# Sample-group attention: queries stationary with streamed keys, and value products in four column groups

### Which function is being tuned?

```python
def nsa_sample(...):                      # DEC_BATCH = 8, 8 query heads on 2 KV heads of 64, PAST_LEN = 2048
    kc = compress(full_rows(pool_kc, kcr), ...)          # 127 compressed keys for each sample and KV head
    vc = compress(full_rows(pool_vc, vcr), ...)
    o_cmp, p_grp = cmp_attend(q, kc, vc, q_pos)
    tok = block_tokens(select_blocks(p_grp, q_pos, PAST_LEN + Q))   # best 16 blocks of 64 tokens
    kg, vg = gather_paged(pool_ks, ...), gather_paged(pool_vs, ...)
    o_sel = gathered_attend(q, kg, vg, tok, q_pos)       # softmax(q k) v over the selected tokens
    o_win = band_attend(q, kw, vw, ...)                  # the same over the last 512
    return combine_branches(a_gate, o_cmp, o_sel, o_win), ...
```

### Which lines change?

Key scores: the queries of four samples (32 columns) become the stationary operand, and four pages of keys, 512 columns, stream past in each of four products, one for each group of 32 columns of the array. The scores then lie with queries on partitions; ScalarE copies them to SBUF, and TensorE transposes them back, five 128x128 blocks for each sample. VectorE takes the 8 columns of the sample from the result. Window scores go the same way.

Value products: the 16 pages of a sample go round four column groups, each with 32 query columns (those of four samples) as weights and its own 32 partitions of PSUM; a product with a constant of ones folds the four partial sums and takes the 8 rows that belong to the sample. All eight samples have value buffers of their own, the last two in the space of the normalised input, and are taken in the order 6, 7, 0 to 5. The value pages come from two queues instead of three.

```diff
+    c["fold"] = (p[:, None] % 32 == np.arange(32)[None, :]) * 1.0
...
-        QD = take(NS * 8).rearrange("p (b h) -> p b h", b=NS)
+        QDr = take(NS * 8)
+        QD = QDr.rearrange("p (b h) -> p b h", b=NS)
+        RAW, RAWw = rs[:, 0:512], gst[:, 0:128]
...
-        NV = 6
         VP = [PG[i // 3].rearrange("p g k n -> p (g k n)")[:, i % 3 * 2048:(i % 3 + 1) * 2048].rearrange("p (g f) -> p g f", g=NPAGE)
-              for i in range(NV)]
+              for i in range(6)] + [xn[:, i * 2048:(i + 1) * 2048].rearrange("p (g f) -> p g f", g=NPAGE) for i in range(2)]
+        VORDER = (6, 7, 0, 1, 2, 3, 4, 5)
+        LAST_GATE = max(f for f, (kind, _) in enumerate(FILL_ITEMS) if kind == "gate")
...
-            if b < NV:
+            if b < 6:
                 queue.wait_ge(*at("s_sc_ps", NS - 2 + b // 3))
             else:
-                queue.wait_ge(*at("s_pv", b - NV))
-            for pg in (range(0, 6), range(6, 11), range(11, NPAGE))[lane]:
-                queue.dma_start(VP[b % NV][:, pg], io["pages_v"][page(queue, b, pg)].rearrange("a p n -> p (a n)")).then_inc(
-                    *moved("pages_v", b, lane, lane=NV * lane + b % NV))
+                queue.wait_ge(*at("tile", start["fill"] + LAST_GATE))
+            for pg in range(lane, NPAGE, 2):
+                queue.dma_start(VP[b][:, pg], io["pages_v"][page(queue, b, pg)].rearrange("a p n -> p (a n)")).then_inc(
+                    *moved("pages_v", b, lane, lane=NS * lane + b))
...
-                        if b >= 1:
-                            pe.wait_ge(*at("s_scores", b - 1))
-                        for pg in range(NPAGE):
-                            ins = nc.tensor.matmul(PS[:, 2, pg * 8:pg * 8 + 8], p_[:, pg, 2, :], QD[:, b, :], start=True, stop=True)
-                        nc.tensor.matmul(PS[0:1, 2, 128:136], KV[:, 2, T + b:T + b + 1], QD[:, b, :], start=True, stop=True)
+                        four = QDr[:, b // 4 * 32:b // 4 * 32 + 32]
+                        for c in range(4):
+                            nc.tensor.matmul(PS[32 * c:32 * c + 32, 2, :], four, p_[:, 4 * c:4 * c + 4, 2, :], start=True, stop=True,
+                                             tile_position=(0, 32 * c))
                         pe.wait_ge(*at("win", b))
+                        if b >= 2:
+                            pe.wait_ge(*at("s_cmp_scores", b - 2))
                         for i in range(4):
-                            nc.tensor.matmul(PS[:, 2, 136 + i * 8:144 + i * 8], WIN[b % 2][:, i * 128:(i + 1) * 128], QD[:, b, :], start=True, stop=True)
-                        ins = nc.tensor.matmul(PS[0:1, 2, 168:176], KV[:, 4, T + b:T + b + 1], QD[:, b, :], start=True, stop=True)
+                            nc.tensor.matmul(PS[32 * i:32 * i + 32, 6, 128:256], four, WIN[b % 2][:, i * 128:(i + 1) * 128], start=True, stop=True,
+                                             tile_position=(0, 32 * i))
+                        nc.tensor.matmul(PS[0:1, 6, 16:24], KV[:, 2, T + b:T + b + 1], QD[:, b, :], start=True, stop=True)
+                        ins = nc.tensor.matmul(PS[0:1, 6, 24:32], KV[:, 4, T + b:T + b + 1], QD[:, b, :], start=True, stop=True)
                         ins.then_inc(*step("pe", "s_sc_ps", b))
...
+                    if b < NS:
+                        pe.wait_ge(*at("s_raw", b))
+                        nc.tensor.transpose(PS[:, 6, 256:384], RAWw, id128)
+                        for k in range(4):
+                            ins = nc.tensor.transpose(PS[:, 2, k * 128:(k + 1) * 128], RAW[:, k * 128:(k + 1) * 128], id128)
+                        ins.then_inc(*step("pe", "s_row_ps", b))
...
-                for b in range(NS):
-                    o = slice(b * 8, b * 8 + 8)
-                    out = PS[0:8, 6 + b // 4, b % 4 * 128:b % 4 * 128 + 128]
-                    for lane in range(3):
+                for b in VORDER:
+                    o = slice(b // 4 * 32, b // 4 * 32 + 32)
+                    out = [PS[32 * c:32 * c + 32, 6 + b // 4, b % 4 * 128:b % 4 * 128 + 128] for c in range(4)]
+                    for lane in range(2):
                         pe.wait_ge(*at("pages_v", b, lane))
                     pe.wait_ge(*at("windows_v", b))
                     for pg in range(NPAGE):
-                        nc.tensor.matmul(out, SC_[:, pg, o], VP[b % NV][:, pg, :], start=pg == 0, stop=False)
-                    nc.tensor.matmul(out, SC_[0:1, 16, o], ONEW[0:1, 0, b, :], start=False, stop=False)
+                        nc.tensor.matmul(out[pg % 4], SC_[:, pg, o], VP[b][:, pg, :], start=pg < 4, stop=False, tile_position=(0, 32 * (pg % 4)))
                     for i in range(4):
-                        nc.tensor.matmul(out, SC_[:, 17 + i, o], VPw[b][:, i, :], start=False, stop=False)
-                    nc.tensor.matmul(out, SC_[0:1, 21, o], ONEW[0:1, 1, b, :], start=False, stop=False)
-                    ins = nc.tensor.matmul(out, SC_[0:127, 22, o], VCs[0:127, b, :], start=False, stop=True)
+                        nc.tensor.matmul(out[i], SC_[:, 17 + i, o], VPw[b][:, i, :], start=False, stop=i == 3, tile_position=(0, 32 * i))
+                    nc.tensor.matmul(out[0], SC_[0:1, 16, o], ONEW[0:1, 0, b, :], start=False, stop=True, tile_position=(0, 0))
+                    nc.tensor.matmul(out[1], SC_[0:1, 21, o], ONEW[0:1, 1, b, :], start=False, stop=True, tile_position=(0, 32))
+                    ins = nc.tensor.matmul(out[2], SC_[0:127, 22, o], VCs[0:127, b, :], start=False, stop=True, tile_position=(0, 64))
                     ins.then_inc(*step("pe", "s_pv", b))
-                pe.wait_ge(*at("s_o"))
-                for b in range(NS):
-                    ins = nc.tensor.transpose(PS[:, 5, b * 8:b * 8 + 8], OH[0:8, b * 128:b * 128 + 128], id128[0:8, 0:8])
+                for x in range(2):
+                    pe.wait_ge(*at("s_o", x))
+                    for b in range(4 * x, 4 * x + 4):
+                        ins = nc.tensor.matmul(PS[:, 5, b * 8:b * 8 + 8], OH[:, b * 128:b * 128 + 128],
+                                               C("fold")[:, b % 4 * 8:b % 4 * 8 + 8], start=True, stop=True)
                 ins.then_inc(*step("pe", "s_o_ps"))
...
+                        act.wait_ge(*at("s_sc_ps", b))
+                        if b >= 1:
+                            act.wait_ge(*at("s_row_ps", b - 1))
+                        else:
+                            act.wait_ge(*at("gate_out", 23))
+                        nc.scalar.copy(RAW, PS[:, 2, :]).then_inc(*step("act"))
+                        nc.scalar.copy(RAWw, PS[:, 6, 128:256]).then_inc(*step("act", "s_raw", b))
...
-                    if br == "cmp":
-                        for b in range(3):
-                            value_pages(act, b, 2)
-                for b in range(3, NS):
-                    value_pages(act, b, 2)
...
+                        v.wait_ge(*at("s_row_ps", b))
+                        rows_ = PS[:, 2, :].rearrange("p (k c n) -> p k c n", k=4, c=4)[:, :, :, h:h + 8]
+                        nc.vector.tensor_scalar(SC_[:, 0:16, o].rearrange("p (c k) n -> p k c n", k=4), rows_, SCALE, None, ALU.mult).then_inc(*step("dve"))
+                        nc.vector.tensor_scalar(SC_[0:1, 16, o], PS[0:1, 6, 16:24], SCALE, None, ALU.mult).then_inc(*step("dve"))
+                        nc.vector.tensor_scalar(SC_[:, 17:21, o], v3(PS[:, 6, 256:384], 4)[:, :, h:h + 8], SCALE, None, ALU.mult).then_inc(*step("dve"))
+                        nc.vector.tensor_scalar(SC_[0:1, 21, o], PS[0:1, 6, 24:32], SCALE, None, ALU.mult).then_inc(*step("dve", "s_scores", b))
...
-                v.wait_ge(*at("s_pv", NS - 1))
-                nc.vector.tensor_copy(v3(OH[0:8, :], 2), PS[0:8, 6:8, :]).then_inc(*step("dve", "s_o"))
+                for x in range(2):
+                    v.wait_ge(*at("s_pv", VORDER[5 + 2 * x]))
+                    nc.vector.tensor_copy(OH[:, x * 512:(x + 1) * 512], PS[:, 6 + x, :]).then_inc(*step("dve", "s_o", x))
...
+                for b in VORDER[0:2]:
+                    value_pages(sp, b, 0)
                 for g in range(start["merge"], start["merge"] + RING):
                     weights_in(g)
-                for b in range(NS):
+                for b in VORDER[2:5]:
                     value_pages(sp, b, 0)
-                    if b == 0:
-                        sp.wait_ge(*at("qd"))
-                        sp.wait_ge(*at("s_kvc_ps", NS - 1))
-                    sp.dma_start(VPw[b], io["win_v"][:, b]).then_inc(*moved("windows_v", b, lane=b % NV))
+                sp.wait_ge(*at("qd"))
+                sp.wait_ge(*at("s_kvc_ps", NS - 1))
+                for b in VORDER[0:5]:
+                    sp.dma_start(VPw[b], io["win_v"][:, b]).then_inc(*moved("windows_v", b, lane=b))
+                for b in VORDER[5:]:
+                    value_pages(sp, b, 0)
+                    sp.dma_start(VPw[b], io["win_v"][:, b]).then_inc(*moved("windows_v", b, lane=b))
```

(9 more changed lines are left out.)

### Where does the old version spend its time?

The page is one execution under the profiler, slowest core; times in us unless marked ns, Lnnn a source line. Parts: engine busy times, 40 slices in busy tenths (PEclk is TensorE's granted clock), DMA queues, the critical chain, the costliest instruction groups (busy, mean ns, idle before and its releaser), DMA issues.

```text
span 1752.9 us, 26348 instructions
## 1 busy us (share of the span) xinstructions
PE 1571.8 (90%) x10933; PEld 1290.5 (74%) x10933; DVE 746.6 (43%) x1299; ACT 269.0 (15%) x521; POOL 100.1 (6%) x184
## 2 busy tenths in 40 slices
PE   4999899999999897889977899759988999999994
PEld 3887699987866686667654688646877888888883
DVE  4226774334555712434342100130227665456654
ACT  1014201110332102233332010100011000000001
POOL 0000000000000003000000222301000000000000
PEclk9999999999998988999898887759999999999997
DMA  4223210010230156612210456443321230312211
GB/s 154 73 82 87 75 32 28 29 50 28 85 105 24 60 195 152 122 61 85 70 52 19 139 192 197 128 122 109 140 96 49 97 144 9 135 49 97 84 61 49
DMA packets 67929, 156.14 MB, mean 89 GB/s; under 512 B 13425, under 2 KB 32946, under 8 KB 66498
## 3 DMA queue, kind: packets, MB, share of 16 engines
q1 hardware_dynamic: 42194, 97.01, 16.7%
q0 software_dynamic: 16400, 48.43, 9.0%
q10 hardware_dynamic: 9216, 9.02, 1.5%
HBM read 140.52 MB, written 18.04 MB: 90 GB/s over the span
## 4 chain that ended last, share of the span: by engine, by line
PE 83%; DVE 9%; ACT 4%; issue 2%; DMA 2%; POOL 0%; ACTq 0%; DVEq 0%; POOLq 0%
PE PS L2059 23%; PE PS L250 19%; PE PS L240 13%; PE PS L1681 4%; PE PS L1765 2%; PE PS L1709 2%; PE PS L1430 1%; PE PS L1405 1%; PE PS L1436 1%; PE PS L573 1%; PE PS L585 1%; PE PS L586 1%; ACT arena L1465 1%; DMA arena<-gate_rows 1%; PE PS L265 1%
## 5 line engine op out<-in xcount | busy, mean ns | idle before, releaser
L240 PE MATMUL PS<-xn,ring 128*128 128x260 f32 x1152 | 279.3, 397 | 18.5 <-DVE xn L332 5.8
L2059 PE MATMUL PS<-arena 128*128 128x260 f32 x1208 | 275.7, 382 | 0.0
L240 PEld LDWEIGHTS PS<-xn,ring 128*128 128x128 f32 x1152 | 222.5, 197 | 62.7 <-DVE xn L332 6.6
L2059 PEld LDWEIGHTS PS<-arena 128*128 128x128 f32 x1208 | 229.6, 190 | 35.4
L250 PE MATMUL PS<-xn,ring 128*128 128x260 f32 x928 | 206.0, 385 | 1.5 <-DVEq L259 1.5
L250 PEld LDWEIGHTS PS<-xn,ring 128*128 128x128 f32 x928 | 177.2, 191 | 29.0 <-DVEq L259 1.6
L250 PE MATMUL PS<-arena,ring 128*128 128x260 f32 x512 | 120.2, 397 | 2.2 <-DVE arena L1964 1.6
L250 PEld LDWEIGHTS PS<-arena,ring 128*128 128x128 f32 x512 | 100.9, 199 | 18.9 <-DVE arena L1964 2.0
L2059 PE MATMUL PS<-xn,arena 128*128 128x260 f32 x304 | 74.8, 390 | 8.1 <-DVE xn L2117 8.1
L1681 PE MATMUL PS<-arena 128*128 128x256 f32 x256 | 73.6, 457 | 2.4 <-DVE arena L1821 2.4
L2059 PEld LDWEIGHTS PS<-xn,arena 128*128 128x128 f32 x304 | 58.7, 194 | 18.4 <-issue 8.4
(11 more groups left out here) (466 smaller groups left out, 2140.3 us busy)
## 6 DMA issues: line engine op xcount, KB each, us to landing
ring<-in_w SPq DMA_DIRECT2D x73, 512.0 KB, 3.6
ring<-in_w_up SPq DMA_DIRECT2D x28, 512.0 KB, 4.3
arena<-in_pages SPq DMA_DIRECT2D x64, 192.0 KB, 3.8
arena<-in_pages POOLq DMA_DIRECT2D x64, 192.0 KB, 3.8
arena<-in_w_up SPq DMA_DIRECT2D x16, 512.0 KB, 4.3
gate_rows<-gst ACTq DMA_DIRECT2D x24, 260.0 KB, 3.9
arena<-gate_rows POOLq DMA_DIRECT2D x24, 260.0 KB, 3.3
ring<-in_w SPq DMA_DIRECT2D x24, 256.0 KB, 2.9
```

What stands on the lines that cost most here:

```text
L240: ins = nc.tensor.matmul(PS[:, 2 * bank + half, 0:HALF], weight(g, k), XN[:, k, half * HALF:(half + 1) * HALF], start=k == 0, stop=k == KT ...
L2059: ins = nc.tensor.matmul(product_ps(n, x), w[:, k * 128:(k + 1) * 128], src[:, k, :], start=k == 0, stop=k == kts - 1)
```

### How fast was the old version?

| | |
|---|---|
| median of 3 runs | 1763.02 us |
| the profiled execution, its own time | 1754.64 us |
| its span in the profile | 1752.9 us |
| mean granted TensorE clock | 0.927 |
| TensorE busy | 1571.8 us, 90% |
| VectorE busy | 746.6 us, 43% |
| ScalarE busy | 269.0 us, 15% |
| TensorE on the chain that ended last | 83% of the span |

### Faster or slower?

The kernel now needs 3.7% less time.

The changed kernel took a median of 1699.49 us (1695.85 to 1699.73, four runs) against 1762.6 us (1761.69 to 1764.18) for the kernel before: a ratio of 0.9632, 95% interval 0.9616 to 0.9649. The profiled execution took 1699.38 us, its span is 1697.7 us. In a later comparison it took 1695.94 us against 1757.72, a ratio of 0.9626 (0.9589 to 0.9662).

A forecast was written before the change was run, and what follows sets the result against it. TensorE was taken to bound the kernel in both changed places, the page loop and the value products. Savings of 26 us in the key rounds and 25 us in the value products sum to 51 us, giving 1712 us, range 1690 to 1738.

The forecast's parts named there:

- key term: In the page loop, new key and window scores save about 3.3 us a round, 26 us over eight rounds.
- value term: At the end of the sample group's path, value products fall from 44 us to 16 to 19, counted as 25 saved.
- That column groups overlap: In key scores and value products, the four column groups run side by side; the value floor is 29 ns a record.
- The round outside the compression products: In each page-loop round, 8.0 us pass outside compression and its shifted sums; about 3.3 us of a round is lost.
- a little: In the value products, GpSimd issues 64 pages at 1.15 us, 74 us, which may slightly hold the last samples.
- The way to a slower kernel: In the page loop, clock stays at 1.2 GHz, eight rounds lose 40 us, time about 1780 us; chance of slower 0.05.

### Why was the forecast right, and which terms were off?

The forecast was 1712 us, from 26 us saved in the key rounds and 25 in the value products; the kernel took 1699.49 us instead of 1762.6. The main cause is what was forecast: TensorE no longer spends the sample phase on products of eight columns, one after the other. From its first compression product to the merge phase the sample phase takes 167.5 us instead of 235.0. The page loop gives 46.8 us of that, the value products 20.6. That the total of 51 us came near the measured 63 is partly luck: the key term was 20.8 us too small, the value term 4.4 too large, and in the profiles the part ahead of the sample phase hid 11.4 us of the gain.

**That column groups overlap** was right, for both places. With all value products put through one group, a sample's sixteen pages take 3.50 us and the value stretch 46.95; with four groups the pages take 0.89 us (from 1142.08 to 1142.97) and a sample 1.77. This is 27 of the 29 us that the value part saves when its pages are there. The Trainium skill, "TensorEngine Tiling (Array Packing)", section "Performance Considerations", names the change of the key scores, swapping the streaming and the stationary operand and using four column tiles when one dimension is 32, and, without the swap, that of the value products. Its section "Overview" gives up to 4x for a dimension of at most 32, and the 3.9x on the value pages (3.50 against 0.89 us) agrees.

**The key term was sized too small: 26 us forecast, 46.8 measured.** Two steps of it failed.

- The round outside the compression products was forecast to lose 3.3 us; it lost 4.2, or 33.5 over the loop. The 3.3 is not added up there: scores and window took 5.8 us in the round it read, and 5.8 less the forecast's 2 for the new ones and 1 for the transposes is 2.8. The sum still counted these 2 us on the path. In the trace the scores run in the time in which ScalarE and VectorE make the next operand, and VectorE scales them only after that operand instead of before it.
- The clock was in the forecast only as a danger. It became a gain of 13.2 us: the eight groups of compression products, unchanged in code, went from 73.1 to 59.8 us, and the loop from 0.78 to 0.95 of the 2.4 GHz level. Some 3.6 of the 33.5 us above are the clock as well: the products that finish the compressed keys and values, also unchanged, take 0.80 us instead of 1.31 in seven rounds. With the key scores alone put back as they were, the groups took 73.1 us again and the clock 0.76. Sixteen unused products of eight columns added to each round brought 66.4 us and a clock of 0.81; nine unused products of 256 columns in the same place brought 57.2 us and 0.98. TensorE was busy 98% of the one loop and 97% of the other, so between these two, of one run each, the kind of product ahead went with the fall, and not idle time. Why the clock falls behind such products stays open. The Trainium skill, "TensorE: Matmul & The Clock Gate", Part 1, says that activity releases the clock and idling takes it back; the softmaxes, with TensorE busy 13 of 36 us, agree with 0.50, while a loop busy 98% of its time at 0.81 is not told by that sentence.

**The value term was sized too large: 25 us forecast, 20.6 measured,** because the feed cost more than "a little". The products themselves were quicker than forecast: a sample takes 1.77 us where 2 were expected, and with its pages there the value part saves 29.3 us; the late feed took 8.75 of them back. (The forecast's 44 us for the old value products ran only from the first to the last start of the page products; to the last value product it was 46.) The forecast itself had the number, 64 pages at 1.15 us on GpSimd's queue, 74 us, but did not set it against the shorter rounds. In the trace the last page is issued at 1152.1, when seven samples are done, and TensorE waits 5.8 us; the last sample and the fold of the partial sums then run at the lower clock (3.58 us for the fold instead of 1.90). With sixteen pages moved to ScalarE's queue, which the change had relieved of its value pages, the stretch takes 19.0 us instead of 28.3, and the kernel 1685.7 us instead of 1695.9 on the same chip. The Trainium skill, "DMA: Bandwidth & Descriptors", section "Issuing engines are not separate DMA queues", says that another issuing engine saves only the time to start transfers, usually small beside the transfer itself; here that time was the limit, at 154 GB/s in the softmax stretch against 252 GB/s in the loop before it.

**The two parts do not add up.** With its pages there the value part saves 29.3 us and the key part 46.8, together 76; the sample phase lost 67.4. The faster rounds took away the time in which the value pages used to land, and 9 us went back into that wait.

**The way to a slower kernel** needed more short gaps to hold the clock at 1.2 GHz. Gaps did appear, most likely since the pages now come barely in time: one wait of 1.34 us was followed by a group of 8.83 us instead of 6.91. That is a cost of 2 us for that round, not 40 over all. That case also left the value products 23 us of gain with column groups that do not overlap; with all value products in one group, the value part saved 1.9 us.

What stays open is the part ahead of the sample phase, which ended at 982 to 995 us in the profiles with the same work. In the two profiles that were compared it is 11.4 us longer for the changed kernel, which is why their spans differ by 55.2 us and their sample phases by 67.4. A second profile of the changed kernel began late as well, at 993.2 us, so that the change itself lengthens this part is not ruled out; but four kernels with the same code ahead of the sample phase ended it at 981.9 to 988.4. The late profiles had the lower clock in a stretch of that part (0.85 to 0.86 against 0.88 to 0.93); what makes it vary was not tried.

### What carries over to other kernels?

When a product has few moving columns and a full weight load for each, swap the operands and spread the products over the column groups; then look for what was hidden behind the old products, first of all the loads. Count a consumer's new pace against the queue's issuing pace (here 1.15 us a page on one queue), not only against its bandwidth, and use a queue that is idle before the wait. And price the neighbours of a changed stretch at the clock that the stretch leaves them: unchanged products moved by 13 us here.

### What did the runs show of the hardware that I had not expected?

A TensorE that was busy 98% of a stretch was granted 0.81 of its full clock with sixteen eight-column products in each round, and 0.98 with nine products of 256 columns in the same place. Adding 4.1 us of wide products to each of eight rounds left the whole time at 1700.4 us, against 1699.5 without them: the loop grew by 22 us, 10 of which came back as the loads behind caught up; another 9 are the part ahead of the sample phase, which was that much shorter in this profile and differs between profiles.
